# Shared expert rows placed by the number of own rows on each DMA engine, in a fused decoder layer on eight cores

**Profiler page.** One profiled execution on the slowest core, in us unless ns is written; L12 is line 12 of the kernel. 1 busy time (PEld: TensorE's weight loads), 2 busy tenths in 40 slices (PEclk: granted clock), 3 DMA queues, 4 the chain that ended last, 5 costly groups with the idle time before them and its releaser, 6 DMA issues.

```text
span 734.0 us, 6030 instructions; the slowest of 8 cores (725.0 to 734.0 us)
## 1 busy us (share of the span) xinstructions
PE 468.8 (64%) x2431; PEld 220.5 (30%) x2431; DVE 346.7 (47%) x546; ACT 87.5 (12%) x196; POOL 64.7 (9%) x89
## 2 busy tenths in 40 slices
PE   0519549998966675565347695556448666766765
PEld 0417437776522232122014410101223231222211
DVE  0764467465544452843513651102947723422566
ACT  2101010101200000003002100101110121222212
POOL 1000000000000000000000000000012212211240
PEclk9857859898998888888657788666688877887988
DMA  8999999999999999999999799999999999999993
GB/s 253 330 341 334 336 343 336 342 344 338 344 343 341 341 343 338 345 335 346 330 339 338 260 306 329 342 352 338 343 336 345 338 342 337 343 343 332 330 335 144
DMA packets 21065, 241.70 MB, mean 329 GB/s; under 512 B 3997, under 2 KB 4765, under 8 KB 4893
## 3 DMA queue, kind: packets, MB, share of 16 engines
q0 software_dynamic: 12240, 147.84, 58.5%
q1 hardware_dynamic: 8208, 93.02, 37.8%
q10 hardware_dynamic: 590, 0.45, 0.2%
HBM read 260.59 MB, written 0.26 MB: 355 GB/s over the span
## 4 chain that ended last, share of the span: by engine, by line
DMA 72%; PE 17%; DVE 8%; issue 2%; ACT 1%; POOL 0%; ACTq 0%; DVEq 0%; POOLq 0%
DMA ring<-w_ada 19%; DMA wring<-w_p 17%; DMA rows<-experts,idx 11%; DMA ring<-w_gate 6%; DMA wring<-w_pq 6%; DMA wring<-w_uk 6%; DMA rows<-experts,idx_m 4%; DMA wring<-w_out 3%; PE ps L659 3%; DVE acc L1042 2%; DVE rows L1327 2%; PE ps L498 2%; PE ps L485 2%; PE ps L854 2%; PE ps L480 1%
## 5 line engine op out<-in xcount | busy, mean ns | idle before, releaser
L1042 DVE SCALAR_TENSOR_TENSOR acc<-ring,small,acc 128x1024 f32<-128x1024 f32 (+1 forms) x105 | 182.8, 1741 | 98.8 <-DMA ring<-w_ada 95.8
L498 PE MATMUL ps<-wring,hT 128*128 128x512 f32 x128 | 78.7, 772 | 49.7 <-DMA wring<-w_p 48.9
L1327 DVE SCALAR_TENSOR_TENSOR rows<-rows,ps 128x1024 f32<-128x1024 f32 x64 | 75.2, 1218 | 35.3 <-DMA rows<-experts,idx 33.1
L775 PE MATMUL ps<-hbw,sel 96*128 96x512 bf16 x128 | 42.5, 425 | 33.3 <-DVE rows L1327 32.0
L485 PE MATMUL ps<-hT,wring 128*128 128x256 f32 x256 | 60.3, 389 | 0.0
L498 PEld LDWEIGHTS ps<-wring,hT 128*128 128x128 f32 x128 | 30.2, 247 | 97.5 <-DMA wring<-w_p 60.1
L485 PEld LDWEIGHTS ps<-hT,wring 128*128 128x128 f32 x256 | 48.0, 193 | 13.1 <-issue 7.1
L403 POOL DMA_DIRECT2D ring<-w_ada x40 | 21.3, 535 | 339.7 <-DVE acc L1042 338.8
L480 PE MATMUL ps<-hT,wring 128*128 128x256 f32 x128 | 37.7, 447 | 13.6 <-ACT hT L888 13.6
L854 PE MATMUL ps<-rows,mixw 128*32 128x512 f32 x256 | 39.9, 730 | 0.0
L407 POOL DMA_INDIRECT rows<-experts,idx x27 | 26.8, 991 | 126.4 <-PE ps L854 73.5
(11 more groups left out here) (290 smaller groups left out, 440.0 us busy)
## 6 DMA issues: line engine op xcount, KB each, us to landing
ring<-w_ada POOLq DMA_DIRECT2D x40, 2048.0 KB, 34.5
wring<-w_p SPq DMA_DIRECT2D x16, 1408.0 KB, 33.6
wring<-w_out SPq DMA_DIRECT2D x8, 2048.0 KB, 22.0
wring<-w_pq SPq DMA_DIRECT2D x8, 2048.0 KB, 21.4
wring<-w_p SPq DMA_DIRECT2D x8, 1600.0 KB, 27.7
wring<-w_gate SPq DMA_DIRECT2D x5, 2048.0 KB, 31.6
ring<-w_gate POOLq DMA_DIRECT2D x3, 2048.0 KB, 30.3
wring<-w_uq SPq DMA_DIRECT2D x3, 1536.0 KB, 35.6
```

Of the source, the lines that this page charges most:

```text
L498: mm(ps[:, n, :], hT[:, k, t * P:(t + 1) * P], w_tile(m)[:, c * 512:(c + 1) * 512], start=k == 0, stop=k == KD - 1)
L775: last = mm(ps[:, 1 + 2 * hf + n, :], sel[:, t, :], hbw[:, c0:c0 + CB], start=True, stop=True)
L1042: ins = stt(a, src, cs[:, k:k + 1], a, ALU.mult, ALU.add)
L1327: stt(half, half, 1.0, flat(ps[:, 1 + 2 * hf:3 + 2 * hf, :]), ALU.mult, ALU.mult, accum_out=dots[:, i, hf:hf + 1]).then_inc(u_dot, 1)
```

**Timings so far.**

| | before |
|---|---|
| median of 3 runs | 732.32 us (731.59 to 733.46) |
| profiled execution, slowest core (0) | span 734.0 us; all cores 725.0 to 734.0 us |
| busy: PE / PEld / DVE / ACT / POOL | 64% / 30% / 47% / 12% / 9% |
| DMA over the span | 241.70 MB, mean 329 GB/s |
| chain that ended last | DMA 72%, PE 17%, DVE 8%, issue 2%, ACT 1% |
| of it `rows<-experts,idx` / `rows<-experts,idx_m` | 11% / 4% |

**Computes.**

```python
def peer(h, w_q, sub_k1, sub_k2, u_tab, v_tab):     # h: 256 x 2048, tables: 16384 x 2048
    q = (hf @ w_q).reshape(T, H, 2, PEER_DKEY // 2)                 # H = 8 heads
    s1 = jnp.einsum('thd,hnd->thn', q[:, :, 0], sub_k1)             # 128 keys each
    s2 = jnp.einsum('thd,hnd->thn', q[:, :, 1], sub_k2)
    v1, i1 = lax.top_k(s1, K)                                       # K = 16
    v2, i2 = lax.top_k(s2, K)
    cand = (v1[..., :, None] + v2[..., None, :]).reshape(T, H, K * K)
    cand_id = (i1[..., :, None] * PEER_NKEYS + i2[..., None, :]).reshape(T, H, K * K)
    top, slot = lax.top_k(cand, K)
    ids = jnp.take_along_axis(cand_id, slot, axis=-1).reshape(T, H * K)   # 128 experts a token
    g = jax.nn.softmax(top, axis=-1).reshape(T, H * K)
    ...
    a = jax.nn.gelu(jnp.einsum('cd,ckd->ck', hc, u_tab[ic]), approximate=False) * gc
    return jnp.einsum('ck,ckd->cd', a, v_tab[ic])
```

**Modification.** Before, place numbers were constants in a fixed order of the partitions. Now DVE counts for each partition its own rows in even and in odd tokens (odd tokens lie turned by 64 partitions), a product with ones sums the counts by DMA engine (`dma_engine(p)` is the kernel's map of partition to engine), each place gets a level (own rows of the place's engine against all others, plus its depth in the engine's list of 40 places), and a product with 1/8 over the clamped levels turns it into the place's rank. The shared rows go to the lowest ranks.

```diff
+ENGINES = 16
+DEPTH = MULTI * P // ENGINES
...
+def dma_engine(p):
+
+    return 8 * (p >> 6) + ((p >> 2) & 7)
...
+    t[:, C_SLOPE + 3] = dma_engine(np.arange(P))
+    t[:, C_SLOPE + 4] = dma_engine(np.arange(P) ^ (P // 2))
...
@@ tensor @@
             first_half(0)
+            pe.wait_ge(own_ok, 1)
+            for b in range(2):
+                last = mm(ps[:, 0, 64:64 + ENGINES], ones[:, :], own_of[:, b * ENGINES:(b + 1) * ENGINES],
+                          start=b == 0, stop=b == 1)
+            last.then_inc(own_sum, 1)
+            pe.wait_ge(level_ok, 1)
+            level_row = level[:, :, :].rearrange("p s l -> p (s l)")
+            mm(ps[:, 5, :], eighth[:, :], level_row[:, 0:CB], start=True, stop=True)
+            mm(ps[:, 6, 0:MULTI * P - CB], eighth[:, :], level_row[:, CB:MULTI * P], start=True, stop=True).then_inc(level_sum, 1)
 
             pe.wait_ge(place_ok, ROW)
@@ vector, ahead of the keys @@
             for b in range(2):
-                ins = copy(numbers[:, 0, b * 64:(b + 1) * 64].rearrange("p (h e w) -> p h e w", h=2, e=8),
-                           count_b[:, :].rearrange("p (h w b e) -> p b h e w", h=2, w=4, b=2)[:, b])
+                ins = copy(numbers[:, 0, b * 64:(b + 1) * 64].rearrange("p (h e w) -> p e h w", h=2, e=8),
+                           iota[:, 0:8].rearrange("p (h w) -> p h w", h=2).unsqueeze(1).to_broadcast([P, 8, 2, 4]))
             link(ins)
-            for s in reversed(range(MULTI)):
-                ins = ts(numbers[:, s, :], numbers[:, 0, :], float(1 + s * P), None, ALU.add)
+            for s in range(1, MULTI):
+                ins = ts(numbers[:, s, :], numbers[:, 0, :], float(8 * s), None, ALU.add)
+            nc.vector.memset(eighth[:, :], 0.125)
@@ vector, after the look-ups @@
             link(ts(rest_a, slot[:, :], 0.0, None, ALU.is_equal))
+            link(rsum_of(own_count, by_turn(rest_a, 0, OWN), AX))
+            for b, engine in enumerate((my_engine, my_other)):
+                ins = ts(own_of[:, b * ENGINES:(b + 1) * ENGINES], iota, engine, own_count[:, b:b + 1], ALU.is_equal, ALU.mult)
+            ins.then_inc(own_ok, 1)
+            ts(behind, iota, my_engine, None, ALU.is_gt)
...
             ins.then_inc(gate_ok, 1)
+            dve.wait_ge(own_sum, 1)
+            link(stt(unused, iota, my_engine, ps[:, 0, 64:64 + ENGINES], ALU.is_equal, ALU.mult, accum_out=mine))
+            link(stt(ahead_of, ps[:, 0, 64:64 + ENGINES], mine, behind, ALU.subtract, ALU.add))
+            by_place = [t[:, :, :].rearrange("p s (b h e w) -> p b h s e w", b=2, h=2, e=8) for t in (level, numbers)]
+            for b in range(2):
+                for h in range(2):
+                    of_all = ahead_of[:, 8 * b:8 * (b + 1)].unsqueeze(1).unsqueeze(3).to_broadcast([P, MULTI, 8, 4])
+                    ins = tt(by_place[0][:, b, h], of_all, by_place[1][:, b, h], ALU.add)
+            link(ins)
+            ts(level[:, :, :], level[:, :, :], 0.0, float(DEPTH), ALU.max, ALU.min).then_inc(level_ok, 1)
+            dve.wait_ge(level_sum, 1)
+            link(ts(numbers[:, :, :].rearrange("p s l -> p (s l)"), flat(ps[:, 5:7, :])[:, 0:MULTI * P], 1.0, None, ALU.add))
             for k in range(ROW):
```

More of the change, by code:

```diff
@@ L200, in build @@
     rank = at("rank", z + 512, [P, NK])
+    level = at("level", z + 8192, [P, MULTI, P], F16)
     gw = at("gw", z + 1024, [P, OWN, 3 * ROW], BF16)
@@ L262, in build @@
     ident_b = at("ident_b", z + 9088, [P, P], BF16)
+    eighth = at("eighth", z + 9344, [P, P], F16)
     ident, rot, iota = cst[:, C_ID:C_ID + P], cst[0:ROPE, C_ROT:C_ROT + ROPE], cst[:, C_IOTA:C_IOTA + PK]
@@ L297, in build @@
     idx_mf = rwork[:, 1748:1748 + 3 * MULTI].rearrange("p (s v) -> p s v", s=MULTI)
+    own_count, own_of = rwork[:, 0:2], rwork[:, 16:48]
+    behind, ahead_of, mine, unused = rwork[:, 48:64], rwork[:, 64:80], rwork[:, 80:81], rwork[:, 96:112]
+    my_engine, my_other = cst[:, C_SLOPE + 3:C_SLOPE + 4], cst[:, C_SLOPE + 4:C_SLOPE + 5]
     def place(k, s):
@@ L339, in build @@
         place_ok, idxs_ok = sem("place_ok"), sem("idxs_ok")
+        own_ok, own_sum, level_ok, level_sum = map(sem, ("own_ok", "own_sum", "level_ok", "level_sum"))
         gate_used, pd_mm, pd_ev = map(sem, ("gate_used", "pd_mm", "pd_ev"))
```

**Outcome.** The edit hardly moved the run time (-0.36%).

The changed kernel takes 730.09 us (median of 22 runs, 726.70 to 733.17), against 732.23 us before (22 runs beside them): ratio 0.9964, 95% interval 0.9950 to 0.9978. The ratios in this document aren't the plain quotients of the two medians (here 0.9971), but each quotient lies inside the interval of its ratio. The forecast was 728.8 us.

What follows compares the result with a forecast made beforehand. From 600 us the kernel waits for expert-table rows, each tile held by its fullest DMA engine. 732.3 - 4.0 (idle share) + 0.5 (remaining unevenness) = 728.8 us, delay hidden; 8 in 10 between 725.5 and 732.5.

Steps and rivals of the forecast that it cites:

- The prize: Expert-row gathers, 660 to 724 us: levelling rows over DMA engines removes idle share, 4.0 us at most on the slowest core.
- unevenness within tiles: Last gather tiles: some own rows stay uneven, which no total can mend; 0.5 us taken off the gain.
- the fall of the rate together with the share: Gathers after 660 us: 339 GB/s falls to 329, 332, 322 as some engines run out of rows.
- The cost: Before the first shared gather: twelve DVE instructions and two PE trips, some 5 us later, vanishing in the gather queue.
- The way to the other side: Hand-over to shared gathers: queue too shallow, 5 us delay passed on, 733.8 us or 735; slower given 0.09.

**Why the prediction was right, and where it was too large.**

**The main cause.** Over the 37 gathers some of a core's 16 DMA engines had more rows of the expert table to bring than others, and each tile waits for its fullest engine, so near the end some engines stood idle. The change evens out the rows: the fullest engine's surplus over the mean fell from 11.2 to 1.0 rows (mean of the eight cores), and the kernel became 0.36% faster (ratio 0.9964, 0.9950 to 0.9978; 730.09 us). Two runs show that it is this and nothing else in the change. With all the new work but the old order of places the kernel took 730.73 us, ratio 1.0001 (0.9988 to 1.0015). With the counts negated, so that the shared rows go to the fullest engines, it took 736.28 us, ratio 1.0059 (1.0037 to 1.0080), with one DVE instruction as the only difference from the changed kernel. The prediction had the direction and this cause, and its range held the result; two of its sizes were off, and one of its readings, as follows.

**The prize: mechanism right, size too large.** I read the gain off the idle share of the slowest core before the last landing, 4.0 us, took 0.5 us off for unevenness within tiles, and forecast 3.5 us. Measured are 2.1 us between the medians, 2.6 us by the ratio 0.9964; between the kernel with the new work and the old order (1.0001) and the changed kernel it is 0.37%, 2.7 us. The term that was mis-sized is the prize, and it was read from one core of one execution. On core 0 the idle time of the DMA engines from 620 us to about the last landing did fall by more than 4.0 us, from 9.2 to 2.5 us. But it was the worst of the eight (mean 6.3 us), and in another execution another core is the slowest. For the mean core, idle time went from 6.67 us with the old order to 3.44 us with the levelling and the two new products moved ahead of TensorE's last gate tile, 3.2 us less, and its span from 725.2 to 722.4 us, 2.8 us less. About half of the idle time remained though the fullest engine's total stands only one row above the mean; what the rest consists of (rows uneven within single tiles, say) was not tried.

**The rate doesn't belong to the engine alone.** The share is the busy part of a core's 16 DMA engines. I took the fall of the rate together with the share (from 339 GB/s at 1.00 to 329, 332 and 322 GB/s at 0.96, 0.94 and 0.96) to mean that an idle engine's bandwidth is lost. A 16 KB row at 344/16 = 21.5 GB/s takes 0.76 us, so 10.2 rows fewer on the fullest engine would give 7.8 us; the runs gave 0.27 us a row for the mean core. With the rows heaped on the full engines, the mean share of the eight cores at 660 to 680 us was 0.932, and they still moved 343.4 GB/s a core, against 344.0 GB/s at 0.995 in the changed kernel. Part of it moved to other cores: cores 1 and 7, at shares of 0.98 and 0.97, had 365 and 368 GB/s, while cores 0 and 6, at 0.85 and 0.88, had 323 and 325. So while few engines are idle the busy ones go faster and take up their part; only at 680 to 700 us, at a share of 0.866, did the rate fall to 306.2 GB/s. The end of core 0 in the kernel before shows the same between cores:

```profile
712.00:714.00 2.00, 1.87 (x11) 0.34 (x10) 1.68 (x5) 0.59 (x2) 0.66 (x1) 0.50 1.00 381
714.00:716.00 2.00, 2.00 (x11) 0.43 (x4) 0.78 (x2) 0.59 (x2) 0.00 (x0) 0.50 1.04 430
716.00:718.00 2.00, 2.00 (x11) 0.20 (x8) 1.88 (x3) 0.00 (x0) 0.00 (x0) 0.53 0.98 410
```

The last two columns are the DMA share and GB/s. Its 16 engines move 381 to 430 GB/s once other cores run out of rows (cores 1, 5 and 7 were at shares of 0.31 to 0.38 from 712 to 718 us), while they moved 339 GB/s with all cores at work. So with all cores at work these 16 engines weren't at their own limit, and what held them depends on the other cores; which shared part it is, no run here shows. The Trainium skill, "HBM Reference", section "Specifications (TRN2)", gives about 358 GB/s as each core's effective part; the 344 GB/s here lie just under it, and the 407 GB/s that core 0 had from 712 to 718 us lie well over it.

**The cost: too small for the slowest core, and hidden all the same.** I priced the new work at 5 us of delay for the first gather of shared rows, by counting instructions: twelve on VectorE (DVE), and two trips through TensorE (PE) at half a microsecond each, a figure that stood on no row. Measured from the first own gather it came 9.1 us later on the slowest core (34.5 us behind it, before 25.4 us), and 3.8 to 7.8 us later on the other seven. The 3.6 us of levels and ranks, with a wait of 0.81 us for the second trip in them, were near the price; what I missed was the wait in front of them, 7.06 us on the slowest core and 1.74 to 3.23 us on the others, because the sum of counts stands behind PE's last gate tiles, which wait for weights. DVE had used just that time to make the masks. The conclusion survived the wrong size: with the new work alone and the old order the kernel is level with the one before (1.0001), and with the levelling and the products ahead of the last gate tile it is at 0.9957, not separable from 0.9964.

**The way to the other side.** The prediction's strongest way to a slower kernel was a queue of gathers too shallow for the delay. It did happen, on one core of the changed kernel's profiled execution: core 0, with the 7.06 us wait, had its DMA engines 88% and then 75% busy from 570 to 590 us, 3.7 us idle. The other seven cores stayed at 0.95 or above. That the wait brought this about is argued, not shown. It is rare enough, or small enough, that neither the kernel with the new work and the old order (1.0001) nor the one with the wait removed (0.9957) shows it in its ratio.

**What to carry to other kernels.**

When a gather leaves rows out, count what is left per DMA engine, not per tile: a tile lands with its fullest engine, and rows that may stand on any partition should go to the emptiest. Price such a gain from the mean of all cores, not from the worst core's profile, and not as surplus rows times one engine's time per row: where the cores share what limits them, the busy engines take up much of what the idle ones leave, and here about a third of that product came out for the mean core (0.27 of 0.76 us a row). Harm can fall on one core: with the shared rows put on the fullest engines, the core with the fullest engine of all lost 0.73 us a row, nearly the whole product. When work is put in front of an issue, look at what the new product stands behind in the other engine's order as well as at its own length.

**What I had not expected.**

- One core's 16 DMA engines moved 430 GB/s for 2 us with the other cores running out of work, and 339 to 342 GB/s with all at work.
- The share of busy DMA engines and the rate part company: 0.932 and 343.4 GB/s in one run, 0.995 and 344.0 GB/s in another (means of eight cores, 660 to 680 us).
- For the mean core the time per surplus row came out the same in both directions, 0.27 us for 10.2 rows less and for 8.5 rows more; for the slowest core it was 0.26 us and 0.50 us by the ratios, with wide intervals.
- The last 40 products on core 0 took 4.54 us before, at a granted clock of 1.00 (2.4 GHz), and 6.36 us in the changed kernel, where the clock stood at 0.50 (1.2 GHz) from 718 to 720 us, 0.57 from 720 to 722 us and 1.00 after that, with PE busy all the while. In the kernel before PE had been busy for only 1.35, 1.15 and 0.93 of each 2 us from 718 to 724 us, at 1.00. That is 1.8 us in the tail of this execution; core 3 of the kernel before had 6.95 us there, at 0.50 from 718 to 722 us, so it is found without the change too.
